# A decoder trunk on one core: mean of squares as split products, v taps and head 1's rows moved, value weights held

### What is the reference?

```python
# layer 0, gated DeltaNet
h = x @ w_in
qkv = silu(causal_dwconv(qkv, conv_w)); q = l2_norm(q); k = l2_norm(k)
o = gated_delta_rule_chunked(q, k, v, g, beta)      # inverts (I + low) per block of 64
o = o * rsqrt(mean(o*o) + 1e-6) * norm_w * silu(gate)
m = o @ w_out
x = layer_norm(alpha * x + m, g, b)
f = (silu(a) * b) @ w_down                           # a, b: convolved halves of x @ w_up
x = layer_norm(alpha * x + f, g, b)
# layer 1, differential attention
q, k, v = split(x @ w_in, 3); q, k = rope(q), rope(k)
p = softmax(q1 k1) - lam * softmax(q2 k2); o = rms_norm(p @ v) * w
```

### What was edited?

The mean of squares becomes two products of split halves with a matrix of ones, and for all heads but the last they stand in the next head's step. Of the three v taps, two move behind the inverse of the blocks of 8; the turning of v moves behind the product of level 8. The rows of head 1 are loaded right behind those of head 0. All eight blocks of value weights get places of their own, the value products run in another order, and the affine part of the layer norm ahead of them is done by VectorE for all four token blocks.

```diff
-POOL_TB = [0, 2, 0, 2]
+POOL_TB = [0, 0, 0, 2]
 # SyncE
             load_row(0)
+            load_row(1)
...
-                if c % 4 == 0:
+                if c % 4 == 0 and c > 8:
                     load_row(c // 4 - 1)
 # ScalarE, step of a head
-                silu(h, e, 3)
                 pe("lt")
...
                 copied(LEVELS[0])
+                silu(h, e, 3)
...
                 pe("o")
                 nc.scalar.activation(PB[e]..., X(e, 2)[:, :], ACT.Square).then_inc(d_act, 1)
+                act.wait_ge(in_sums, 2 * h + (4 if more else 2))
+                act.wait_ge(d_act, 1 + h * ACT_N + ACT_AT["sq"])
+                nc.scalar.activation(sq_hi[:, :], PB[e]..., ACT.Copy).then_inc(d_act, 1)
                 if more:
                     decay(h + 1, 1 - e, 0)
                     tap(h + 1, 3)
                     decay(h + 1, 1 - e, 1)
+                    decay_rows(h + 1, 1 - e)
-                pe("ms")
-                nc.scalar.activation(rms, X(e, 0)[:, :], ACT.Ln, bias=bias_rms).then_inc(d_act, 1)
+                act.wait_ge(mean_done, h + 1)
+                nc.scalar.activation(rms, X(e, 0)[:, :], ACT.Ln, bias=bias_rms, scale=1.0 / P).then_inc(d_act, 1)
 # VectorE, step of a head
+                tap(h, 3, 1)          # behind the blocks' inverse and the decay product
+                tap(h, 3, 2)
+                masked(0)
                 pe("kt")
                 nc.vector.tensor_tensor(RW[e]..., bc(bege), ALU.mult).then_inc(d_dve, 1)
-                masked(0)
...
                 gated(h, e)
+                gated_lo(h, e)        # sq_lo = squares - sq_hi
                 if more:
-                    for j in range(3):
-                        tap(h + 1, 3, j)
+                    tap(h + 1, 3, 0)
 # TensorE, step of a head
+            def mean_square(h, e):
+                pe.wait_ge(d_act, 1 + h * ACT_N + ACT_AT["sq hi"])
+                nc.tensor.matmul(X(e, 0)[:, :], ones_r[:, :], sq_hi[:, :], start=True, stop=False)
+                pe.wait_ge(o_dve, O_N * h + O_AT["sq lo"])
+                nc.tensor.matmul(X(e, 0)[:, :], ones_r[:, :], sq_lo[:, :], start=False,
+                                 stop=True).then_inc(mean_done, 1)
                 four(2, cols(kT), None, turn=True)
+                if not first:
+                    mean_square(h - 1, 1 - e)
                 fill(2)
...
-                fill(20)
+                fill(17)
...
-                fill(4)
-                (wait for v's silu, turn v)
-                fill(1)
-                dve("P8"); act("TT8"); part(1, TT, PB, 8, 0)
-                fill(6)
+                fill(9)
+                dve("P8"); act("TT8"); part(1, TT, PB, 8, 0)
+                fill(2)
+                (wait for v's silu, turn v)
+                fill(3)
...
                 fill(5)
-                act("sq")
-                nc.tensor.matmul(X(e, 0)[:, :], mean_h[:, :], PB[e]..., start=True, stop=True).then_inc(d_pe, 1)
+                if not more:
+                    mean_square(h, e)
 # TensorE, the seam
-                        if l == 0 and tb == NT - 1 and k == JT - HELD + 2:
-                            turn_out(1, 0)
+                        if l == 0 and tb == NT - 1 and k >= JT - 2:
+                            turn_out(1, k - JT + 2)
...
-            v_unit(0, 0); turn_out(1, 1); v_unit(0, 1); v_unit(1, 0); v_unit(1, 1); turn_out(1, 2)
-            (blocks 0, 1 with weights 2, 3); turn_out(1, 3); (blocks 2, 3 with weights 0 to 3)
-            for k in range(HELD, KT):
-                for tb in range(NT):
-                    v_unit(tb, k)
+            for tb, k in itertools.product(range(NT), range(HELD)):
+                if (tb, k) in ((1, 2), (2, 2)):
+                    turn_out(1, tb + 1)
+                v_unit(tb, k)
+            for tb, k in itertools.product(range(NT - 1), range(HELD, KT)):
+                v_unit(tb, k)
...
             project_qk(0, 0, 0, 2 * KT)
-            pe.wait_ge(v_out, 2 * NT)
+            pe.wait_ge(v_out, 2 * (NT - 1))
             rotate(0, 0)
+            v_unit(NT - 1, HELD)
+            rotate(0, 1)
+            for k in range(HELD + 1, KT):
+                v_unit(NT - 1, k)
             step(0, 0)            # whose own rotate(0, 1) is left out
```

More of the change, by code:

```diff
@@ L115 @@
 SOLVE = ["c0"] + [f"{k}{m}" for m in range(BASE - 2, 0, -1) for k in "ca"]
-PE_AT, PE_N = numbered(["kk", "qk", "kt", "lt", "bc"] + levels(["tt", "vt"], inside=("tt",))
-                       + ["v0", "w", "S0", "v1", "S1", "v2", "S2", "v3", "o", "ms"])
-DVE_AT, DVE_N = numbered(["L", "Lb", "Lc", "R", *SOLVE, "T0", "A", "Rw", "P8", "kd", "T8", "P16", "T16", "P32", "Rv", "T32",
+PE_AT, PE_N = numbered(["kk", "qk", "kt", "lt", "bc"] + levels(["tt"], ["vt"], inside=("tt",))
+                       + ["v0", "w", "S0", "v1", "S1", "v2", "S2", "v3", "o"])
+DVE_AT, DVE_N = numbered(["L", "Lb", "Lc", "R", *SOLVE, "T0", "A", "P8", "Rw", "kd", "T8", "P16", "T16", "P32", "Rv", "T32",
                           "P64", "TT64", "S0", "S1", "S2"])
-O_AT, O_N = numbered(["o1", "og", "hi", "lo"])
-ACT_AT, ACT_N = numbered(["LT", *[f"TT{s}" for s in LEVELS], "v0", "w", "v1", "v2", "v3", "sq", "ln", "rms"])
+O_AT, O_N = numbered(["o1", "sq lo", "og", "hi", "lo"])
+ACT_AT, ACT_N = numbered(["LT", *[f"TT{s}" for s in LEVELS], "v0", "w", "v1", "v2", "v3", "sq", "sq hi", "ln", "rms"])
 DEC_AT, DEC_N = numbered(["DD", "DT", "er"])
@@ L185, in build @@
         ones_r = sb("ones_r", [P, P], F32R)
-        mean_h = sb("mean_h", [P, P])
         swap = sb("swap", [P, P])
@@ L268, in build @@
                   place("uh", 2, "att_lo2", [P, SLOT], F32R), place("uh", 11, "att_lo3", [P, SLOT], F32R)]
-        v_hi = [place("y", 4 * i, f"v_hi{i}", [P, SLOT], F32R) for i in BOTH]
-        v_lo = [place("y", 4 * i + 2, f"v_lo{i}", [P, SLOT], F32R) for i in BOTH]
+        v_places = [(region, 4 * i) for region in ("y", "uh0", "ul0", "ul") for i in BOTH]
+        v_hi = [place(region, s, f"v_hi{i}", [P, SLOT], F32R) for i, (region, s) in enumerate(v_places)]
+        v_lo = [place(region, s + 2, f"v_lo{i}", [P, SLOT], F32R) for i, (region, s) in enumerate(v_places)]
         def chunk_at(c):
-            if C_V <= c < C_V + 2:
+            if C_V <= c < C_V + KT:
                 return v_hi[c - C_V], v_lo[c - C_V]
@@ L314, in build @@
         wab_act, wab_dve, abT_act = sem("wab_act"), sem("wab_dve"), sem("abT_act")
+        mean_done = sem("mean_done")
         t_pe, t_dve, t_act, v_head = sem("t_pe"), sem("t_dve"), sem("t_act"), sem("v_head")
@@ L363, in split_hi, with split_hi_after @@
             nc.scalar.activation(w_hi[:, s, :], raw[:, (base + r) % RAW, :], ACT.Copy).then_inc(hi_ready, 1)
+        def split_hi_after(act, c, count):
+            act.wait_ge(raw_loaded[c % RAW], 16 * (c // RAW + 1))
+            act.wait_ge(chunk_done, count)
+            nc.scalar.activation(w_hi[:, c % WS, :], raw[:, c % RAW, :], ACT.Copy).then_inc(hi_ready, 1)
         def split_lo(dve, base, it, r):
@@ L540, in _ @@
             select(from_mid[0:P // 2, 0:P // 2], ALU.is_ge, -1.0, 0, [[1, P // 2]], -1)
-            made(nc.gpsimd.memset(mean_h[:, :], 1.0 / P))
             made(nc.gpsimd.memset(same[:, :], 1.0))
@@ L596, in _ @@
             pool.wait_ge(rope_act, 2)
-            pool.wait_ge(v_out, 2 * NT)
             def rope_cos(g, kind):
@@ L611, in _ @@
             rope_cos(0, 1)
+            pool.wait_ge(v_out, 2 * NT)
             take_v(0)
@@ L802, in step @@
                                      ACT.Square).then_inc(d_act, 1)
+                act.wait_ge(in_sums, 2 * h + (4 if more else 2))
+                act.wait_ge(d_act, 1 + h * ACT_N + ACT_AT["sq"])
+                nc.scalar.activation(sq_hi[:, :], PB[e][:, :, :].rearrange("p n t -> p (n t)"),
+                                     ACT.Copy).then_inc(d_act, 1)
                 if more:
@@ L806, in step @@
                     decay(h + 1, 1 - e, 1)
+                    decay_rows(h + 1, 1 - e)
                 rms = LT[e][:, :, :].rearrange("p n t -> p (n t)")
-                pe("ms")
-                nc.scalar.activation(rms, X(e, 0)[:, :], ACT.Ln, bias=bias_rms).then_inc(d_act, 1)
+                act.wait_ge(mean_done, h + 1)
+                nc.scalar.activation(rms, X(e, 0)[:, :], ACT.Ln, bias=bias_rms, scale=1.0 / P).then_inc(d_act, 1)
                 act.wait_ge(d_act, 1 + h * ACT_N + ACT_AT["ln"])
                 nc.scalar.activation(rms, rms, ACT.Exp, scale=-0.5).then_inc(d_act, 1)
-                if more:
-                    decay_rows(h + 1, 1 - e)
             tap(0, 1)
@@ L888, in down @@
                         nc.scalar.activation(small[:, 2:4], small[:, 0:2], ACT.Exp).then_inc(lam_act, 1)
+                u_free = (chunk_done, C_DOWN[0] + JT - HELD)
                 if l == 0:
@@ L893, in down @@
                 deviation(i, 0)
+                if l == 0:
+                    hold_hi(act, C_V + 2, u_free)
                 deviation(i, 1)
                 if l == 0:
```

(94 more changed lines are left out.)

### What does the profiler show before the change?

How to read it: one execution, slowest core, us unless ns; L and a number is a source line. 1 busy time by engine, 2 the same in 40 slices (tenths; PEclk the granted TensorE clock), 3 DMA queues, 4 the chain that set the end, 5 groups by cost and what they waited for, 6 DMA issues and landing times.

```text
span 1418.9 us, 20021 instructions
## 1 busy us (share of the span) xinstructions
PE 1383.6 (98%) x7038; PEld 1135.0 (80%) x7038; DVE 869.4 (61%) x1362; ACT 635.3 (45%) x1033; POOL 80.8 (6%) x91
## 2 busy tenths in 40 slices
PE   8799999999999999999999999999999999999997
PEld 7688888888788888888888776667788888888886
DVE  4576677777586666666425537777686666664226
ACT  5666556666224444443212235666424444443211
POOL 3000000000000000000002011111000000000002
PEclk9999999999999999999999999999999999999999
DMA  6222111211222333334332222121223333334231
GB/s 195 55 65 68 45 51 52 63 55 60 75 60 67 100 100 89 103 96 152 105 104 74 89 60 60 45 74 59 90 60 89 89 103 92 100 118 134 89 104 60
DMA packets 157728, 118.85 MB, mean 84 GB/s; under 512 B 5899, under 2 KB 145645, under 8 KB 157677
## 3 DMA queue, kind: packets, MB, share of 16 engines
q1 hardware_dynamic: 157676, 118.17, 27.7%
HBM read 116.04 MB, written 2.11 MB: 83 GB/s over the span
## 4 chain that ended last, share of the span: by engine, by line
PE 90%; DVE 5%; ACT 3%; DMA 1%; issue 1%; SPq 0%; DVEq 0%; ACTq 0%
PE bank L1666 13%; PE bank L1668 13%; PE bank L1667 13%; PE bank L1681 10%; PE bank L1654 8%; PE bank L1655 8%; PE bank L1656 8%; PE bank L1735 3%; PE bank L2062 1%; PE bank L1742 1%; PE bank L2080 1%; PE bank L1733 1%; PE bank L2023 1%; PE bank L1751 1%; PE bank L1632 1%
## 5 line engine op out<-in xcount | busy, mean ns | idle before, releaser
L368 DVE TENSOR_TENSOR w_lo<-raw,w_hi 128x1024 fp32r<-128x1024 f32 x194 | 237.7, 1227 | 241.9 <-ACT w_hi L363 236.6
L1666 PE MATMUL bank<-x_hi,w_hi 128*128 128x512 f32 (+1 forms) x912 | 348.6, 382 | 2.6 <-DVE x_lo L1042 2.0
L1668 PE MATMUL bank<-x_hi,w_lo 128*128 128x512 f32 (+1 forms) x912 | 340.5, 373 | 0.0
L1667 PE MATMUL bank<-x_lo,w_hi 128*128 128x512 f32 (+1 forms) x912 | 340.2, 373 | 0.0
L363 ACT ACTIVATE w_hi<-raw 128x1024 fp32r<-128x1024 f32 x186 | 195.1, 1051 | 166.6 <-PE bank L1656 139.5
L1666 PEld LDWEIGHTS bank<-x_hi,w_hi 128*128 128x128 f32 x912 | 172.2, 189 | 33.8 <-DVE x_lo L1042 2.4
L1667 PEld LDWEIGHTS bank<-x_lo,w_hi 128*128 128x128 f32 x912 | 172.3, 189 | 30.2 <-issue 1.9
L1668 PEld LDWEIGHTS bank<-x_hi,w_lo 128*128 128x128 f32 x912 | 172.0, 189 | 30.4
L1654 PE MATMUL bank<-w_hi,u_hi 128*128 128x512 f32 x416 | 164.2, 395 | 0.6 <-DVE w_lo L368 0.6
L1656 PE MATMUL bank<-w_hi,u_lo 128*128 128x512 f32 x416 | 162.0, 389 | 0.0
L1655 PE MATMUL bank<-w_lo,u_hi 128*128 128x512 f32 x416 | 161.9, 389 | 0.0
(11 more groups left out here) (294 smaller groups left out, 2000.2 us busy)
## 6 DMA issues: line engine op xcount, KB each, us to landing
raw<-in_ffn_w_up SPq DMA_DIRECT2D x88, 512.0 KB, 3.8
raw<-in_ffn_w_down SPq DMA_DIRECT2D x44, 512.0 KB, 3.3
raw<-in_gdn_w_in SPq DMA_DIRECT2D x32, 512.0 KB, 4.1
raw<-in_diff_w_in SPq DMA_DIRECT2D x24, 512.0 KB, 3.8
raw<-in_gdn_w_out SPq DMA_DIRECT2D x8, 512.0 KB, 3.3
raw<-in_diff_w_out SPq DMA_DIRECT2D x8, 512.0 KB, 3.3
x_tok<-in_x SPq DMA_DIRECT2D x4, 512.0 KB, 5.9
ROW<-decay_rows SPq DMA_DIRECT2D x8, 256.0 KB, 4.6
```

What stands on the lines that cost most here:

```text
L368: nc.vector.tensor_tensor(w_lo[:, s, :], raw[:, (base + r) % RAW, :], w_hi[:, s, :].bitcast(F32), ALU.subtract).then_inc(lo_ready, 1)
L1666: nc.tensor.matmul(out, hi, x_hi[:, k, cols], start=(k == 0), stop=False)
L1667: nc.tensor.matmul(out, hi, x_lo[:, k, cols], start=False, stop=False)
L1668: ins = nc.tensor.matmul(out, lo, x_hi[:, k, cols], start=False, stop=last)
```

### What were the times without the change?

| | |
|---|---|
| median of 3 | 1420.54 us (1420.31 to 1422.06) |
| profiled execution | 1420.63 us, its span 1418.9 us |
| TensorE busy | 1383.6 us, 98% |
| VectorE, ScalarE busy | 869.4 us (61%), 635.3 us (45%) |
| chain that ended last | PE 90%, DVE 5%, ACT 3%, DMA 1% |
| L1849, product with mean_h | 16 records, mean 644 ns, 2.2 us idle before it over 7 waits |
| granted clock, 58.0 to 65.4 / 65.4 to 67.1 / 67.1 to 70.0 / 70.0 to 72.0 us | 0.80 / 0.50 / 0.62 / 1.00 |

### What was expected?

TensorE was taken to bound the kernel, busy for 98% of the span. The terms 6.9 - 0.6 + 6.8 + 3.2 = 16.3 us saved gave 1404.2 us, range 1401.0 to 1409.0.

### Did it help?

Slower: a run takes 2.6% more time than it did.

| | before | after |
|---|---|---|
| median | 1421.05 us (4 runs) | 1457.99 us (4 runs, 1456.77 to 1458.9) |
| ratio | | 1.0257, 95% interval 1.0245 to 1.027 |
| span of the profiled execution | 1418.9 us | 1455.1 us |
| TensorE busy | 1383.6 us | 1396.2 us |
| mean granted clock | 0.995 | 0.979 |

The account below looks back on a forecast made before the run.

Parts of the forecast that it names:

- The step that failed: v taps moved behind the inverse on VectorE: 1.6 us of work, about 1 us to spare, so no term was charged.
- The strongest way to slower: Taps and later mean make the first level 2.9 us late in seven heads: 20 us, 1424.5 us; chance of slower 0.03.
- Mean of squares as a split pair: Heads 0 to 6: split products replace the full-precision mean and its wait, saving 0.99 us per head, 6.9 us.
- Head 0: Head 1's rows early shorten TensorE's 6.1 us wait; about 1.2 us stays, 1.9 us of low clock goes: 6.8 us saved.
- Last head: In the last head the pair keeps its place but waits for two more copies: 0.6 us lost.
- Seam between the layers: Value products and a held-back block cover waits for x_lo and kr: 3.6 us, less 0.4 us for tighter vector work.

### Why was the prediction wrong?

The forecast was 1404.2 us, 16.3 us faster; measured was 1458.0 us, 37 us slower.

**The main cause** is that a buffer was freed late. With the second and third v tap (a tap is one shifted multiply-add of the convolution, on VectorE) moved from behind the inverse of the blocks to ahead of its recurrence, and nothing else changed, the kernel took 1407.6 us in place of 1458.0 us: their late place cost 50.4 us. The rest of the change is worth 13.3 us against the kernel before, and the two together make the 37 us of loss.

**The step that failed** is "The v taps move behind the inverse on VectorE, 1.6 us where I find about 1 us to spare after the earlier start; no term". It counted the taps as work on VectorE, and asked what comes behind them there. It did not ask what the third tap frees. The bank of the v projection is also that of the next head's q projection, and TensorE, which works in program order, comes to that projection in the middle of the step. With the taps behind the inverse of the blocks, TensorE stands for 4.1 to 4.7 us in each of seven heads, and for 5.6 us in the last. Putting the two taps back to the end of the step before, with all else of the change kept, gave 1413.4 us, that is 44.6 us less; moving only the v part in the old kernel cost 45.5 us; and giving only the semaphore that frees the bank late, with the taps' work early, cost 30 us.

The rule of the Trainium skill that bears on it is in "PSUM — Partial Sum Buffer", section "PSUM bank collisions raise a hardware error": accesses to a bank are to be guarded by semaphore, by bank and quadrant or simply by bank, and not by address. This kernel does so, and here the guard's price is seen, 4.21 us in head 1; the error itself no run here shows.

**The pause cost more than its length.** After 4.2 us without a product the granted clock was 0.50, the level of 1.2 GHz, for 4.8 us: from the first product behind the pause to the start of the first level's transposes 5.8 us passed in head 1. With 16 products that compute nothing put into the pause, the clock stayed at 1.00, this took 3.3 us, and the whole kernel 19.5 us less. The trace before had this too, after the 6.1 us pause of head 0, and the prediction priced it there (1.9 us); it had no pause in the loop to apply it to. The Trainium skill, "TensorE: Matmul & The Clock Gate", section "HAM oscillation — how this bites in real kernels", describes this for waits that come back in every turn of a loop, each followed by a start at the low clock; the changed kernel's trace agrees, with the clock at 0.50 over the 5 us behind the wait in each of the eight heads.

**The strongest way to slower** was named as taps, late mean, ln, exp and a table load making the first level late by 2.9 us per head. That was not it: the inverse's result was done at 103.07 in head 1, and from head 1 to head 6 TensorE's only wait of 0.2 us or more was the one for the third tap. What waited was a product that needs none of these values; it needed only the bank.

**What remains of the sum** can be checked in the kernel with the taps between the decay product and the inverse's recurrence, 1407.6 us, in which the late release is gone:

- Mean of squares as a split pair, 0.99 us forecast for a head: the head period fell by 0.85 us, from 42.17 to 41.32 us, so the mechanism held. With all taps ahead of the decay product the period was 42.0 us: there TensorE waited up to 0.9 us for VectorE, and most of the gain went there.
- Head 0, where the forecast had 6.8 us for the early rows of decays and the clock: from its first product of keys to that of head 1 it took 50.7 us before and 44.3 us here, 6.4 us less, of which 1.45 us is the mean that left the end of this head. So 5.0 us. The early rows did end the 4.68 us wait for them. But ScalarE still waited for a weight block until 55.99 (the forecast had about 55), and then loaded a function table (1.28 us) ahead of the gate, which v's silu had done before in an idle stretch; TensorE waited 1.4 us for the copy of the turned block inverse, and 1.55 us more in two places ahead of it, for the third tap and for the inverse.
- Last head, 0.6 us of loss forecast: from its first product of keys to the third of the four groups of transposes of x ahead of the feed-forward, 75.3 us against 73.2 us before. Of these 2.1 us, 0.46 us is the pair of head 6 that now stands there; 1.6 us are the last head's own, with waits of 0.71 us and 0.23 us for the halves of the squares and 0.40 us for v's silu among them.
- Seam between the layers, 3.2 us forecast: the changed kernel was 40.9 us behind the old one at these same transposes, and 36.1 us behind at the third group of scores in the first head of attention. So 4.8 us were won; both waits (1.9 us for the low half of x and 1.7 us for the rotated keys) are gone, and the tighter VectorE cost one wait of 0.3 us.

With the loss of the late release taken away, 13.3 us of the 16.3 us were there. That is closer than the single terms were: the seam gave 1.6 us more than its term, which offsets most of the 1.8 us that were missing in head 0.

### What carries over to other kernels?

An instruction that frees a buffer has two dues: when its result is used, and when its buffer is wanted again. Before moving one, look for who increments the semaphore that the busiest engine waits on, and count products to the place where it waits: here the next head's q projection came 24 projection products into the step. Ahead of that the place still mattered. With all taps ahead of the decay product TensorE waited up to 0.9 us for that product; with two of them behind it, no wait of heads 1 to 6 was over 0.2 us. And if TensorE must wait in every turn of a loop, count the slow stretch that can follow: behind the 4.2 us wait here it cost 2.5 us more.

### What did the runs show of the hardware that was not expected?

A pause of 2.7 us in a stream of products can be enough for a slow stretch, but is not always. In the kernel with the taps' work early and only the semaphore that frees the bank given late, the ten products and the first transposing products behind a pause of 2.66 us ran at 0.50. This is the window from that pause on:

```profile
102.80:108.00 5.20, 5.19 (x14) 4.24 (x15) 0.00 (x0) 0.31 (x2) 1.19 (x1) 0.50 0.00 0
```

In two later heads of the same execution a pause of 2.67 us left the clock at 1.00. What decides between the two no run here shows. The eight pauses of 4.1 to 5.6 us of the changed kernel were each followed by a slow stretch, and waits of 0.3 to 1.4 us left the clock at 1.00. And 16 products that compute nothing, 3.9 us of TensorE time in each of seven heads, made the kernel 19.5 us faster (1458.0 to 1438.5 us).
